# Picking a second expert's rows by one-hot products in a fused transformer block with routed experts

## The edit

The rows of expert 1 are now picked in the same way as those of expert 0, into `big` banks 2 and 3; the gather of expert 1 and the turn of its rows are gone. Part 0 (tiles 0 to 2) of expert 1's picks stands between expert 0's part 0 and expert 0's part 1. VectorE makes the low parts of expert 0's rows after two of the four low parts of expert 0's weights, and products start chunk by chunk as soon as `first_lo` says that their rows are there. The four index loads stand together. The final shares of the gates (`rs`) are computed after the first step.

```diff
@@ -354,7 +354,7 @@
         blank = X[:, 2240:2240 + 2 * (NSLOT // P + 2)].bitcast(i32).rearrange("p (n c) -> p n c", c=2)
 
         x1T = late[:, 0:2048].rearrange("p (b k s) -> p b k s", b=4, k=4)
-        chosen = U[:, 0:NT * P].rearrange("p (t s) -> p t s", t=NT)
+        chosen = U[:, 0:2 * NT * P].rearrange("p (e t s) -> p e t s", e=2, t=NT)
         pair = (h2, mix[:, :].rearrange("p (t d) -> p t d", t=NT))
 
         xg = xrp[:, 0:2048].rearrange("p (b d) -> p b d", b=2)
@@ -373,18 +373,21 @@
         am, anm, aes, asum, ard = [sm[:, 24 + 8 * i:32 + 8 * i].rearrange("p (b h) -> p b h", b=2)
                                    for i in range(5)]
         _, rstd2, ssq3, rstd3 = [sm[:, 64 + 4 * i:68 + 4 * i] for i in range(4)]
-        g2c, ssq2, half2, first_root = rt2[:, 0:8], rt2[:, 8:16], rt2[:, 16:20], rt2[:, 20:24]
+        g2c, ssq2, half2 = rt2[:, 0:8], rt2[:, 8:16], rt2[:, 16:20]
+        first_root = rt2[:, 20:28].rearrange("p (e t) -> p e t", e=2)
         epsb = sm[:, 80:81]
         clh = sm[:, 88:96]
 
         rt = [xc[:, 64 * i:64 * i + 64].rearrange("p (t e) -> p t e", t=NT) for i in range(12)]
         rs = [xc[:, 768 + 4 * i:772 + 4 * i] for i in range(16)]
+        places1 = xc[:, 1120:1124]
         rg = [xc[:, 832 + 16 * i:848 + 16 * i].rearrange("p (t e) -> p t e", t=NT) for i in range(8)]
 
 
         banks = {"big": [ctx.enter_context(nc.psum_tensor(f"big{i}", [P, 512], f32)) for i in range(4)],
                  "tp": [ctx.enter_context(nc.psum_tensor(f"tp{i}", [P, 512], f32)) for i in range(2)],
                  "sc": [ctx.enter_context(nc.psum_tensor(f"sc{i}", [P, 512], f32)) for i in range(2)]}
+        chosen_banks = (banks["tp"], banks["big"][2:4])
         rings = {"big": BIG, "tp": TP, "sc": SC}
         full = {r: sem(f"{r}_full") for r in rings}
         free = {(r, by): sem(f"{r}_emptied_{by}") for r in rings for by in "av"}
@@ -789,13 +793,10 @@
                                         bounds_check=2 * T - 1, oob_is_err=False).then_inc(rows_out[h], 16)
 
             pool.wait_ge(slot_out, 16 * 2 * NT)
-            indices(1, 1, 1)
-            indices(0, 0, 0)
+            for i in range(4):
+                indices(i, i % 2, i)
             pool.wait_ge(xg_zero, 1)
             pool.wait_ge(h2_out, 16 * NT)
-            gather(1, 1, 1)
-            for i in range(2):
-                indices(i + 2, i, i + 2)
             pool.wait_ge(n_ready, 1)
             rest = pool.value_load(ntot[0:1, 0:1], min_val=E - 4, max_val=MAXR * E - 4)
             for i in range(IW - 2):
@@ -1124,13 +1125,13 @@
                 after = slice(cols.stop, cols.stop + E)
                 mmul(rb[:, after], cst[:, K_ONE:K_ONE + P], before[:, after], start=True, stop=True).then_inc(full["sc"], 1)
 
-            def chosen_rows(tiles, part):
-
-                pe.wait_ge(chosen_ready, part + 1)
+            def chosen_rows(e, tiles, part):
+
+                pe.wait_ge(chosen_ready, 2 * part + e + 1)
                 for k in range(KT):
                     for t in range(tiles.start, tiles.stop):
-                        ins = mmul(banks["tp"][k // 4][:, (k % 4) * P:(k % 4 + 1) * P], xres[:, t, k * P:(k + 1) * P],
-                                   chosen[:, t, :], start=(t == 0 and k % 4 == 0), stop=(t == NT - 1 and k % 4 == 3))
+                        ins = mmul(chosen_banks[e][k // 4][:, (k % 4) * P:(k % 4 + 1) * P], xres[:, t, k * P:(k + 1) * P],
+                                   chosen[:, e, t, :], start=(t == 0 and k % 4 == 0), stop=(t == NT - 1 and k % 4 == 3))
                 return ins
 
             ranks(slice(0, NT - 1), 0)
@@ -1138,13 +1139,17 @@
             logits(2 * NT - 1)
             pe.wait_ge(*emptied("tp", ("x1", NT - 1, 0)))
             pe.wait_ge(*emptied("tp", ("x1", NT - 1, 1)))
-            chosen_rows(slice(0, NT - 1), 0)
+            chosen_rows(0, slice(0, NT - 1), 0)
             ranks(slice(NT - 1, NT), 1)
-
-            chosen_rows(slice(NT - 1, NT), 1).then_inc(xg_turned, 1)
+            for t in (NT - 2, NT - 1):
+                for h in range(2):
+                    pe.wait_ge(*emptied("big", ("wo", t, h)))
+            chosen_rows(1, slice(0, NT - 1), 0)
+            chosen_rows(0, slice(NT - 1, NT), 1).then_inc(xg_turned, 1)
+            chosen_rows(1, slice(NT - 1, NT), 1).then_inc(xg_turned, 1)
 
             def turn_rows(i, h, first):
-                pe.wait_ge(xg_in[h], (i + h) * 8)
+                pe.wait_ge(xg_in[h], (i - h) * 8)
                 if not first:
                     pe.wait_ge(rows_lo, i)
                 for k in range(KT):
@@ -1153,12 +1158,14 @@
 
             def hidden(i, h, first):
 
-                pe.wait_ge(rows_lo, i + 1)
                 if not first:
+                    pe.wait_ge(rows_lo, i + 1)
 
                     pe.wait_ge(hh_ready, i)
                 bank = banks["sc"][0][:, :].rearrange("p (w f) -> p w f", w=2)
                 for c in range(KC):
+                    if first:
+                        pe.wait_ge(first_lo, c + 1)
                     pe.wait_ge(w13_lo, i * KC + (c + 1))
                     for k in range(KC_K * c, KC_K * (c + 1)):
                         mmul(bank, xgTh[:, h, k, :], w13h[:, :, k], start=(k == 0), stop=False)
@@ -1196,7 +1203,6 @@
                 turn_hidden(i, h, False)
 
             hidden(0, 0, True)
-            turn_rows(1, 1, False)
             turn_hidden(0, 0, True)
             hidden(1, 1, False)
             turn_rows(2, 0, False)
@@ -1501,12 +1507,13 @@
             act_e.wait_ge(w_arg, 2)
             fn(rs[8], rs[7], ACT.Exp).then_inc(w_exp, 1)
 
-            act_e.wait_ge(xg_turned, 1)
-            for k in range(KT):
-                ins = fn(xgTh[:, 0, k, :], banks["tp"][k // 4][:, (k % 4) * P:(k % 4 + 1) * P], ACT.Identity,
-                         scale=g2c[:, k:k + 1])
-                if k % 4 == 3:
-                    ins.then_inc(rows_hi, 1)
+            for e in range(2):
+                act_e.wait_ge(xg_turned, e + 1)
+                for k in range(KT):
+                    ins = fn(xgTh[:, e, k, :], chosen_banks[e][k // 4][:, (k % 4) * P:(k % 4 + 1) * P], ACT.Identity,
+                             scale=g2c[:, k:k + 1])
+                    if k % 4 == 3:
+                        ins.then_inc(first_hi, 1)
             act_e.wait_ge(full["sc"], SC.index(("rank", 1)) + 1)
 
             def step(i, slot, second, first=False, last=False):
@@ -1516,7 +1523,8 @@
                 silu(i, h, second)
                 if not last:
                     w13_parts(i + 1, (slot + 1) % 4, KC - 1)
-                    rows_in(i + 1, 1 - h, first)
+                    if not first:
+                        rows_in(i + 1, 1 - h, False)
                 if not first:
                     rows_done(i - 1, 1 - h)
 
@@ -1992,11 +2000,15 @@
 
             def first_chosen(tiles):
 
-                link(tt(first_root[:, tiles], rt[7][:, tiles, 0], rstd2[:, tiles], MUL))
-                for t in range(tiles.start, tiles.stop):
-                    ins = ts(chosen[:, t, :], cst[:, K_IOTA:K_IOTA + P], rt[8][:, t, 0:1], first_root[:, t:t + 1],
-                             ALU.is_equal, MUL)
-                ins.then_inc(chosen_ready, 1)
+                for e in range(2):
+                    tt(first_root[:, e, tiles], rt[7][:, tiles, e], rstd2[:, tiles], MUL)
+                link(ts(places1[:, tiles], rt[8][:, tiles, 1], -float(P), None, ADD))
+                for e in range(2):
+                    for t in range(tiles.start, tiles.stop):
+                        place_of = places1[:, t:t + 1] if e else rt[8][:, t, 0:1]
+                        ins = ts(chosen[:, e, t, :], cst[:, K_IOTA:K_IOTA + P], place_of, first_root[:, e, t:t + 1],
+                                 ALU.is_equal, MUL)
+                    ins.then_inc(chosen_ready, 1)
 
             cnt, rounds = rs[13][0:1, 0:1], rs[14][0:1, 0:1]
             link(nc.vector.memset(before[:, 0], 0.0))
@@ -2022,6 +2034,28 @@
             first_chosen(last_tile)
             normed(NT - 1)
 
+            def w13_parts(i, slot, c):
+
+                dve.wait_ge(w13_hi, i * KC + (c + 1))
+                tt(w13l[:, :, KC_K * c:KC_K * (c + 1)], w13[slot][:, :, KC_K * c:KC_K * (c + 1)],
+                   w13h[:, :, KC_K * c:KC_K * (c + 1)].bitcast(f32), SUB).then_inc(w13_lo, 1)
+
+            def first_rows(e):
+
+                for k in range(KT):
+                    dve.wait_ge(first_hi, 2 * e + k // 4 + 1)
+                    ins = stt(xgTl[:, e, k, :], chosen_banks[e][k // 4][:, (k % 4) * P:(k % 4 + 1) * P], g2c[:, k:k + 1],
+                              xgTh[:, e, k, :].bitcast(f32), MUL, SUB)
+                    if e == 0 and k % KC_K == KC_K - 1:
+                        ins.then_inc(first_lo, 1)
+                if e == 0:
+                    dve.wait_ge(first_lo, KC)
+                    dve.nop().then_inc(rows_lo, 1)
+                else:
+                    ins.then_inc(rows_lo, 1)
+
```

(27 more changed lines are left out.)

## The program it belongs to

```python
def hier_moe(x, w_group, b_group, w_expert, b_expert, w1, w3, w2):
    ...
    g_logits = (xt @ w_group).astype(jnp.float32) + b_group.astype(jnp.float32)
    _, g_idx = lax.top_k(g_logits, 1)
    ...
    e_sel = jnp.sum(e_logits * g_onehot[:, :, None], axis=1)
    top_v, top_i = lax.top_k(e_sel, TOP_K)
    top_w = jax.nn.softmax(top_v, axis=-1) * g_w
    ...
    for gi in range(N_GROUPS):
        hg = jax.nn.silu(jnp.einsum('td,edf->tef', xt, w1[gi])) * jnp.einsum('td,edf->tef', xt, w3[gi])
        hg = hg.astype(jnp.float32) * combine[:, gi, :, None]
        y = y + jnp.einsum('tef,efd->td', hg, w2[gi].astype(jnp.float32))
    return y.reshape(b, l, d).astype(x.dtype)
```

## Baseline

| | us |
|---|---|
| median of 3 runs | 799.77 (796.97 to 799.94) |
| profiled execution, its own time | 800.98 |
| its span in the profile | 799.3 |
| PE busy | 697.2 (87%) |
| DVE busy | 466.8 (58%) |
| ACT busy | 353.6 (44%) |
| POOL busy | 296.1 (37%) |
| mean granted TensorE clock | 0.945 |

### One profiled run, no edit

How to read it: one execution, slowest core, us unless ns; L and a number is a source line. 1 busy time by engine, 2 the same in 40 slices (tenths; PEclk the granted TensorE clock), 3 DMA queues, 4 the chain that set the end, 5 groups by cost and what they waited for, 6 DMA issues and landing times.

```text
span 799.3 us, 10437 instructions
## 1 busy us (share of the span) xinstructions
PE 697.2 (87%) x3586; PEld 508.2 (64%) x3586; DVE 466.8 (58%) x782; ACT 353.6 (44%) x521; POOL 296.1 (37%) x408
## 2 busy tenths in 40 slices
PE   1997899988999997879999999999858999999940
PEld 1874677776676766667788787455556777666620
DVE  2797844785756557655454246221666777766617
ACT  6435668653666541212324531021145666655403
POOL 2391936443777778805500200000142333323000
PEclk9898999999999998979999999999978999999985
DMA  7330231202110222133223595001449999999436
GB/s 228 90 105 27 79 80 27 54 27 80 53 52 27 80 80 78 44 90 83 73 73 92 175 337 205 0 27 53 134 123 341 369 338 312 344 324 352 145 125 257
DMA packets 113825, 111.56 MB, mean 140 GB/s; under 512 B 15707, under 2 KB 101879, under 8 KB 113720
## 3 DMA queue, kind: packets, MB, share of 16 engines
q1 hardware_dynamic: 106944, 100.15, 39.8%
q0 software_dynamic: 6288, 10.31, 3.9%
q10 hardware_dynamic: 552, 0.56, 0.2%
HBM read 104.49 MB, written 12.66 MB: 147 GB/s over the span
## 4 chain that ended last, share of the span: by engine, by line
PE 72%; DVE 12%; ACT 5%; SPq 3%; issue 3%; DMA 3%; ACTq 1%; POOLq 0%; DVEq 0%
PE big L846 13%; PE big L848 12%; PE big L847 12%; PE big L1106 7%; PE big L1187 5%; PE tp L827 4%; PE sc L1164 3%; PE sc L1165 3%; PE sc L1166 3%; PE big L1041 2%; DMA r<-in_moe_w 2%; DVE wl L488 2%; SPq L599 2%; PE big L922 2%; SPq L603 2%
## 5 line engine op out<-in xcount | busy, mean ns | idle before, releaser
L846 PE MATMUL big<-hnh,wh 128*128 128x512 f32 x336 | 136.7, 407 | 3.8 <-DVE wl L488 3.7
L848 PE MATMUL big<-hnh,wl 128*128 128x512 f32 x336 | 133.4, 397 | 0.0
L847 PE MATMUL big<-hnl,wh 128*128 128x512 f32 x336 | 133.0, 396 | 0.0
L488 DVE TENSOR_TENSOR wl<-wraw,wh 128x1024 fp32r<-128x1024 f32 x52 | 70.4, 1361 | 43.9 <-ACT wh L1265 42.8
L1265 ACT ACTIVATE wh<-wraw 128x1024 fp32r<-128x1024 f32 x58 | 60.6, 1052 | 65.7 <-PE big L848 37.5
L846 PEld LDWEIGHTS big<-hnh,wh 128*128 128x128 f32 x336 | 64.5, 192 | 25.4 <-DVE wl L488 6.7
L848 PEld LDWEIGHTS big<-hnh,wl 128*128 128x128 f32 x336 | 64.3, 191 | 14.2
L847 PEld LDWEIGHTS big<-hnl,wh 128*128 128x128 f32 x336 | 64.7, 193 | 12.9
L1187 PE MATMUL big<-r,late 128*128 128x512 f32 x128 | 58.1, 596 | 4.8 <-DMA r<-in_moe_w 3.5
L1164 PE MATMUL sc<-w13h,xgTh 128*128 128x512 f32 x128 | 53.1, 415 | 8.5 <-DVE xgTl L2079 6.0
L1106 PE MATMUL big<-r,mix 128*128 128x512 f32 x128 | 57.8, 597 | 1.8 <-DVE mix L1787 1.5
(11 more groups left out here) (325 smaller groups left out, 1456.5 us busy)
## 6 DMA issues: line engine op xcount, KB each, us to landing
r<-in_moe_w SPq DMA_DIRECT2D x32, 1024.0 KB, 12.8
wraw<-in_w_in SPq DMA_DIRECT2D x38, 512.0 KB, 3.8
h<-in_moe_w SPq DMA_DIRECT2D x8, 1024.0 KB, 12.3
act<-in_moe_w SPq DMA_DIRECT2D x8, 1024.0 KB, 13.0
wraw<-in_w_branch SPq DMA_DIRECT2D x8, 512.0 KB, 3.8
r<-in_w_out SPq DMA_DIRECT2D x8, 512.0 KB, 8.1
r<-in_x SPq DMA_DIRECT2D x4, 512.0 KB, 6.2
wraw<-in_w_in SPq DMA_DIRECT2D x8, 256.0 KB, 3.6
```

The costliest lines, as they stand in the source:

```text
L488: tensor_tensor(wl[:, m % 2, :], wraw[:, m % WR, :], wh[:, m % 2, :].bitcast(f32), SUB).then_inc(lo_done(m)[0], 1)
L846: mmul(bank[:, :], w[0][:, k, :], rhs[0][:, k, :], start=(k == 0), stop=False)
L847: mmul(bank[:, :], w[0][:, k, :], rhs[1][:, k, :], start=False, stop=False)
L848: ins = mmul(bank[:, :], w[1][:, k, :], rhs[0][:, k, :], start=False, stop=(k == ks - 1))
```

## Timing with the edit

The kernel needs nearly the same time, 0.42% more.

| | median us | ratio to before, 95% interval |
|---|---|---|
| before | 799.77 | |
| changed | 803.67 | 1.0042 [1.0022, 1.0062] |

A forecast was written before the change was run, and what follows sets the result against it. Bounds: TensorE idling on the routed rows' split early, the weight queue later. A 2.2 us later stream less 1.5 us of relief gave 0.7 us later; weighted with -5 us if the stream had slack, 799.0 us, range 793.5 to 803.5.

The forecast's parts named there:

- the wait changed its meaning: SyncE's wait ahead of expert 2's weights: the first odd gather now means expert 3's, near 596 us instead of 593.79.
- a late stream delays the end: Weight stream, taken as full (DMA share 0.99): it sets the end, and the 5 us lead becomes longer waits for weights.
- how late the stream would start: Start of the weight stream, from expert 2's weights on: near 600.4 us instead of 598.20, 2.2 us late.
- a relief of 1.5 us for gathers that leave ahead of the stream: Gathers of rows: two leave ahead of the weight stream, worth an estimated 1.5 us.
- 5 us of gain if the stream had slack: End of the kernel: -5 us if the weight stream had slack, weighed against a sum of 0.7 us later.
- TensorE's lead: Start of the experts: expert 0 near 593 us, expert 1 near 603 instead of 607.99, some 5 us ahead.
- starving of expert 2: Strongest way to slower: the late stream starves expert 2, TensorE falls to the low clock in longer gaps, 805 us.

## Review

### Why the prediction was wrong

The change made the kernel 0.42% slower (803.67 us against 799.77, interval of the ratio 1.0022 to 1.0062); the forecast was 799.0 us with a range of 793.5 to 803.5.

**The main cause.** The weights of expert 2, and all weights behind them, are issued only when the gather of the first odd expert has landed. That was expert 1's gather; the change removed it, so the same wait came to mean expert 3's gather, and the weight stream started at 604.06 us instead of 598.20. The kernel before with nothing changed but a wait that starts its stream as late (603.74 us) took 803.59 us, ratio 1.0058 (1.0036 to 1.0079), which is the loss without a single added pick. The changed kernel without that wait took 794.36 us, ratio 0.9942 (0.9914 to 0.9970). The kernel before without it took 796.34 us, with an overlapping interval (0.9928 to 0.9979): once the stream does not wait, the added picks and VectorE's new order cost nothing that can be seen. With the wait in place they may have a part in how late the gather was, as told below.

**Right: that the wait changed its meaning, and that a late stream delays the end.** The prediction said that the wait which expert 1's gather used to meet would now be met by expert 3's, and it let the weight stream, taken as full, set the end. This was read from the code and from a DMA share of 0.99 while TensorE was waiting. The Trainium skill, DMA: Bandwidth & Descriptors, section Specifications, puts the limit of memory for one core at about 358 GB/s; the trace stands near that and in part above it, with 374, 363 and 346 GB/s in the three stretches of 10 us from 620 to 650 of the kernel before. SyncE's own waits between 580 and 660 us, before and then changed, show how much room the stream had:

```profile
SPq L603 <- PE big L1187: 11.5, 4, 5.3
SPq L607 <- PE big L1194: 0.9, 1, 0.9
```

Before, SyncE waited 11.5 us for TensorE's outputs; the late stream waited 0.9 us and so made part of its delay good. Its issues were 5.9 us late at the first (604.06 for 598.20), 5.4 us at 626.30 (620.91 before) and 3.2 us at 690.45 (687.30 before). So 5.9 us of start cost 3.9 us by the medians, and not the full 5.9.

**Wrong: how late the stream would start.** This is the step that failed. The prediction said 2.2 us; it was 5.9. The gather that SyncE waits for, of the first odd expert that is still gathered, was put near 596 us and was issued at 600.15, against 593.79 before. The 6.4 us are four terms: the last slots came at 586.80 instead of 585.26 (1.5), the step from the last slot store to the first index load took 5.03 instead of 3.84 (1.2), that from the first index load to the first gather, with four loads together, 3.97 instead of 2.95 (1.0), and expert 2's gather with one more index load now stood ahead of the odd one (2.65). The landing gave 0.5 back (3.91 us for 4.41). Of these the prediction named the second gather, the loads and the picks, but its 2.2 us for all of them is less than the second gather and its load alone took. The first term is one of the execution as far as the traces tell: the first 48 picks took 8.54 us here, 8.32 and 6.93 us in two other runs that hold the same picks, and 6.97 to 7.01 in the three without the change, and where they took 6.93 us, the last slot store was issued 10.8 us after the first pick, as in the kernel before (10.9 us; 12.4 us here). The odd gather was then still 4.8 us later than before. The second term goes with VectorE's new order, by these rows of the changed kernel:

```profile
588.50 3.59 POOL L772 DMA_INDIRECT slot_table<-tok,slot_i  x1 [0.30 <-issue]
588.91 2.35 DVE L2040 TENSOR_TENSOR w13l<-r,w13h 128x1024 fp32r<-128x1024 f32 x2
```

The issue of the last slot store takes 3.59 us instead of 0.96 and runs beside the two low parts of weights that the change moved ahead. No run took these away, so this is likely and not shown.

**Wrong: a relief of 1.5 us for gathers that leave ahead of the stream, and 5 us of gain if the stream had slack.** The prediction took 1.5 us off for two gathers that no longer run amid the weights. The gathers of experts 2 and 3 did go ahead of it. But it is they that the stream now waits behind. The estimate left out the time in which the DMA queues lay mostly idle for them: from 600 to 604 us the DMA share was 0.28, where it had been 1.05. The second credit, a chance that TensorE's lead of 5 us would reach the end, drew the sum from 800.5 down to 799. Even with the wait out of both kernels, where the stream started at 14 to 16 us behind the first pick instead of 22 to 28, the lead was worth 1 to 2 us in the end: 4.1 us at the turn of expert 2's rows, 1.6 us at the last turn.

**Mis-weighted: starving of expert 2.** That a late stream starves expert 2 was named as the strongest way to slower, at 805 us, and it is what happened, at 803.67 us. The weights of expert 2 landed at 612.43 us, ScalarE waited 9.8 us for them, and TensorE's lead of 3.5 us at the turn of expert 2's rows had become a lag of 1.0 us one turn later. Two granted stretches show the clock part of it (busy us and count of PE, PEld, DVE, ACT and POOL, then granted clock, DMA share, GB/s):

```profile
616.00:620.00 4.00, 1.54 (x6) 0.48 (x5) 4.00 (x6) 2.08 (x4) 0.00 (x0) 0.97 1.10 350
620.00:623.00 3.00, 3.00 (x8) 2.32 (x9) 0.71 (x2) 0.14 (x1) 1.62 (x2) 0.50 1.08 350
```

TensorE was busy for 1.54 us of 4, and then ran at 0.50 of its clock, which is 1.2 GHz, for 3 us; before, expert 2 started at the full clock (1.00 from 620 to 625). The Trainium skill, TensorE: Matmul & The Clock Gate, in its Part 1, gives 1.2 GHz for an engine that idles and 2.4 GHz for a busy one; the rows agree, 0.50 after the pause and 0.99 from 623 to 630 us.

**Half right: TensorE's lead.** Expert 1 was forecast near 603 and started at 604.52, 3.5 us ahead of before instead of 5. Expert 0 was forecast near 593 and started at 594.32, since its last picks ended at 592.4 and not near 591, and TensorE was then busy with expert 1's last picks until 594.2. In the kernel before TensorE was done with the first 48 picks and the rank products behind them at about 583.6 us; 48 more picks of 7.00 us, as the forecast had them, end at 590.6 us, and expert 0's last 16 come behind them, so 591 us was too early by the forecast's own figures. The wait that set expert 1's start was foreseen too short: 3.85 us for VectorE's gated product, which stands behind the low parts of both experts' rows and three of the next weights. What this lead was worth in the end is the 1 to 2 us told above.

**What stays open.** The traces put 4.5 us of the loss of lead at the starved expert 2 and about 1.6 us at later steps, but no run took one away and kept the other, and none gave the changed kernel the stream start of the kernel before. The changed kernel with its stream started after expert 2's gather, 3.2 us earlier behind the first pick, took 803.73 us, ratio to before 1.0032 (0.9999 to 1.0065), with five of its twelve times below 800 us. So what a microsecond of start is worth there is not settled. Its trace stood 3.3 us ahead of the changed kernel's at the turn of expert 3's rows and 0.7 us behind at the last turn, with 8.1 us of waits for w2 against 4.0; so the start of the stream is not all that sets the end, and what else does is not shown.

### What to carry to other kernels

When a change removes the first event that a semaphore counts, every wait on that count now means a later event: list them, and follow each to what it releases, which here was the whole weight stream and not the gather's reader. Price a later start of a full transfer stream by adding up the issuing queue's steps one by one. Then ask how much the stream can make good: here it had 11.5 us of waits of its own, and 5.9 us of start cost 3.9 us. A lead that compute wins ahead of a full stream turns in part into waits on that stream; with the wait out of both kernels, 4.1 us of lead were 1.6 us thirteen steps later.

### What the runs showed of the hardware

- Index loads of 1 KB amid the weights are slow: the wait for the first of them was 6.15 us (kernel before without the wait) and 6.07 us (changed kernel without it) with the stream running, and 1.78 and 1.74 us ahead of it. The Trainium skill, DMA: Bandwidth & Descriptors, section Issuing engines are not separate DMA queues, says that transfers of GpSimd and SyncE run on the same 16 engines and interleave; these numbers agree.
- All three traces of the changed routing show 3.59 us for the last slot store's issue and 5.03 us from it to the first index load, where the kernels with the old order show 0.96 us and 3.77 to 4.56 us. In all three, VectorE subtracts two parts of `w13l` for 2.35 us during that issue. GpSimd's gathers show the like in both kernels: from the gather at 617.92 us (before) and 628.91 us (changed) on, each starts during such a subtraction and is issued in 1.68 to 1.85 us, while every store of rows (`pair_rows`), which in all cases but one meets no such subtraction, takes 0.97 to 1.03 us, and the gathers of the kernel before at 593.79, 599.17 and 604.87 us, which start outside such a subtraction, take 1.04 to 1.06 us. The two go together; no run took VectorE's work away.
- After an idle time of 2.0 to 2.2 us, 48 equal picks took 6.93 to 7.01 us in four executions and 8.32 and 8.54 us in two. In the slowest the granted clock was 0.50 until 582 us, in the kernel before until 579 us, both having begun the picks at 576.09. Both slow executions hold the changed routing, whose third took 6.93 us; whether the change has a part in it is not shown.
